# Hybrid decoder block on eight cores: probabilities scaled on VectorE and turned by transposes, output products moved behind half the merge, other depths of the weight queue

### What does this kernel compute?

```python
h = rmsnorm(x, norm_mix); proj = h @ w_in              # q, k, v, nsa gates, u, ga, gb
p = masked_softmax(q k^T)                              # selected and window branch
o = g0 * o_cmp + g1 * (p_s @ v_s) + g2 * (p_w @ v_w)   # y_a
y = real(C xs) + d * u; y = gelu(y); y_b = y * sigmoid(y @ w_glu)   # SSM branch
merged = sigmoid(ga) * (y_a @ w_proj_a) + sigmoid(gb) * (y_b @ w_proj_b)
x = x + merged @ w_out
up = causal_dwconv(rmsnorm(x) @ w_up); gate, val = split(up)
x = x + (silu(gate) * val) @ w_down
return rmsnorm(x, norm_final)
```

### What does the change do?

The step's probabilities are scaled in place (88x512) by the reciprocal of the sum and the gate, and turned by four transposes with the plain identity; the turn of the compressed probabilities is a transpose too. The SSM's output products and the gates G14 and G15 come after the attention half of the merge. In the order of weight buffers those freed by the attention (`pv_mm`) and by the output products (`y_mm`) are put right after G13 in place of G15. A load waits for the unit six places before it from G4 to UP2g and from UP20g on, and three places elsewhere. In the final norm the sum of squares is spread by one product with ones, the transposes run before the inverse root is known, ScalarE copies them with the norm's weight, and VectorE multiplies by the inverse root; a few products with ones (`FILL`) run before and between.

```diff
--- before.py
+++ after.py
@@ -74,8 +74,8 @@
 WIDE_AT = {name: n for n, name in enumerate(WIDE)}
 WRING = 3
 AHEAD = 3
-MANY = {n: 6 for n in range(INDEX["GLU0"], INDEX["UP2g"])}
-MANY |= {n: 4 for n in range(INDEX["UP12g"], INDEX["UP20g"])} | {n: 6 for n in range(INDEX["UP20g"], NU)}
+MANY = 6
+MANY_AT = set(range(INDEX["G4"], INDEX["UP2g"])) | set(range(INDEX["UP20g"], NU))
 
 WIDE_BANK = [0, 1, 2, 3, 5, 6, 7, 0]
 V_BANK = [1, 2]
@@ -87,6 +87,7 @@
 SCORE_BANK = [1, 2, 0]
 
 DN_BANK = 4
+FILL = 4
 
 GATE_BANK = [3, 4, 3, 4]
 
@@ -116,7 +117,7 @@
 N_LATE = _columns(LATE, [("gmix", KT), ("gffn", KT), ("gfin", KT), ("cw", 3 * 2 * UPC), ("cb", 2 * UPC)])
 
 
-GATES_IN = [[0, 1], [2], [3, 4], [5, 6], [7], [8], [9], [10, 11], [12], [13], [14], [15]]
+GATES_IN = [[0, 1], [2], [3, 4], [5, 6], [7], [8], [9], [10], [11], [12], [13], []]
 
 
 class Count:
@@ -314,7 +315,8 @@
         ps_in, pre_in, gmix_in, cst_in, late_in, pos_in, mask_in = (sem(n) for n in (
             "ps_in", "pre_in", "gmix_in", "cst_in", "late_in", "pos_in", "mask_in"))
         x_in = [sem(f"x_in{i}") for i in range(4)]
-        dn_mm, fsq_ok, yf_ok, fd_ok, fin_mm = (sem(n) for n in ("dn_mm", "fsq_ok", "yf_ok", "fd_ok", "fin_mm"))
+        dn_mm, fsq_ok, yf_ok, fd_ok, fin_mm, tg_ok = (sem(n) for n in (
+            "dn_mm", "fsq_ok", "yf_ok", "fd_ok", "fin_mm", "tg_ok"))
         pwa_ok, gps, fb_ok, trans_ok, tab_ok, mul_ok, sin_ok, add_ok = (sem(n) for n in (
             "pwa_ok", "gps", "fb_ok", "trans_ok", "tab_ok", "mul_ok", "sin_ok", "add_ok"))
         w_hi, w_lo, w_done = sem("w_hi"), sem("w_lo"), sem("w_done")
@@ -346,7 +348,8 @@
             return INDEX[name] + 1
 
 
-        TAB_, TREE_, PV_ = done("W1V3"), done("G5"), done("G15")
+        TAB_, TREE_, PV_ = done("W1V3"), done("G5"), done("G13")
+        PVS = 4
         raws = (208 * K - RAW) // (4 * K)
         spans = [(RAW + 4 * K * i, None) for i in range(raws)]
         spans += [(WH + 4 * K * (i % 2 * WRING + (i // 2 + 1) % WRING), (done(WIDE[i // 2 - WRING]), None))
@@ -403,7 +406,7 @@
                     if wait is not None:
                         sp.wait_ge(*wait)
                     if n >= AHEAD:
-                        before = place[n - MANY.get(n, AHEAD)]
+                        before = place[n - (MANY if n in MANY_AT else AHEAD)]
                         sp.wait_ge(w_in[before[0]], 16 * before[1])
                     sp.dma_start(slots[s][:], wst[n]).then_inc(w_in[s], 16)
 
@@ -755,7 +758,12 @@
             A.activation(sq2[:].rearrange("p a b -> p (a b)")[:, 0:512], psum(DN_BANK), ACT.Square,
                          accum_out=acc2[:, 1, 0:1]).then_inc(fsq_ok, 1)
             a.wait_ge(var2_ok, 2)
-            A.activation(nt[:, 1, 0:1], nt[:, 0, 0:1], ACT.Sqrt).then_inc(sd2_ok, 1)
+            A.activation(nt[:, 1, 0:OWN], nt[:, 0, 0:OWN], ACT.Sqrt).then_inc(sd2_ok, 1)
+            for o in range(KT):
+                if o % 4 == 0:
+                    a.wait_ge(fin_mm, o // 4 + 1)
+                A.activation(x1[:, o, 0:OWN], psum(5 + o // 4)[:, OWN * (o % 4):OWN * (o % 4) + OWN], ACT.Copy,
+                             scale=lt("gfin")[:, o:o + 1]).then_inc(tg_ok, 1)
 
         @block.tensor
         def _(pe):
@@ -983,8 +991,8 @@
                 if s >= 2:
                     pe.wait_ge(pt_ok, s - 1)
                 for kt in range(NQT):
-                    ins = M.matmul(psum(5 + s % 2)[:, QT * kt:QT * kt + QT], prob[:, s % PROBS, P * kt:P * kt + P],
-                                   diag[:, s % 2], start=True, stop=True)
+                    ins = M.transpose(psum(5 + s % 2)[:, QT * kt:QT * kt + QT], prob[:, s % PROBS, P * kt:P * kt + P],
+                                      c("ident")[0:QT, 0:QT])
                 ins.then_inc(pt_mm, 1)
 
             def values(m):
@@ -1030,12 +1038,9 @@
                 if s == 0:
                     pe.wait_ge(pc_ok, 1)
                     for i in range(NT):
-                        ins = M.matmul(psum(4)[0:NKV * NCP, QT * i:QT * i + QT],
-                                       pc[:, i].rearrange("p a b -> p (a b)"), c("ident")[0:QT, 0:QT],
-                                       start=True, stop=True)
+                        ins = M.transpose(psum(4)[0:NKV * NCP, QT * i:QT * i + QT],
+                                          pc[:, i].rearrange("p a b -> p (a b)"), c("ident")[0:QT, 0:QT])
                     ins.then_inc(pct_mm, 1)
-                if s == 4 * NT - 1:
-                    outputs()
                 turn(s)
                 if s == 3:
                     pe.wait_ge(vc_ok, NKV)
@@ -1050,6 +1055,9 @@
             pe.wait_ge(yt_ok, 1)
             for o in range(KT):
                 project(0, o, yT)
+            outputs()
+            for j in (14, 15):
+                gate(j)
             pe.wait_ge(yg_ok, 1)
             for n in range(NI):
                 ins = narrow(f"GLU{n // 2}", quarter(5, n), yg, 4, 4 * (n % 2), OT, OT - NQ)
@@ -1106,18 +1114,17 @@
             for k in DOWN[UPC // 2]:
                 down(k)
 
-            pe.wait_ge(fsq_ok, 1)
-            for to in range(2):
-                for part in range(2):
-                    ins = M.matmul(psum(7)[COLS[to], 0:1], c("ident")[:, COLS[part]], acc2[:, 1, 0:1],
-                                   start=(part == 0), stop=(part == 1))
-            ins.then_inc(ss2_mm, 1)
+            for i in range(FILL):
+                M.matmul(psum(3)[:, 0:P], ones[:], ones[:], start=True, stop=True)
+            pe.wait_ge(fd_ok, 2)
+            M.matmul(psum(7)[:, 0:OWN], ones[:], cvt[:, 0], start=True, stop=True).then_inc(ss2_mm, 1)
+            for i in range(FILL // 2):
+                M.matmul(psum(3)[:, 0:P], ones[:], ones[:], start=True, stop=True)
             pe.wait_ge(yf_ok, 1)
-            pe.wait_ge(fd_ok, 2)
             for o in range(KT):
                 half = COLS[o // 4]
-                ins = M.matmul(psum(5 + o // 4)[:, OWN * (o % 4):OWN * (o % 4) + OWN],
-                               mg[half, P * (o % 4):P * (o % 4) + P], cvt[half, 0], start=True, stop=True)
+                ins = M.transpose(psum(5 + o // 4)[:, OWN * (o % 4):OWN * (o % 4) + OWN],
+                                  mg[half, P * (o % 4):P * (o % 4) + P], c("ident")[half, half])
                 if o % 4 == 3:
                     ins.then_inc(fin_mm, 1)
 
@@ -1435,9 +1442,7 @@
                 v.wait_ge(e_ok, s + 1)
                 ts(sums, sums, 1e-30, ALU.max)
                 own.step(V.reciprocal(sums, sums))
-                if s >= 2:
-                    v.wait_ge(pt_mm, s - 1)
-                V.tensor_scalar(diag[:, s % 2], c("ident")[0:QT, 0:QT], sums, gt[:, i, 3 * kv + 1 + b:3 * kv + 2 + b],
+                V.tensor_scalar(prob[:, s % PROBS], prob[:, s % PROBS], sums, gt[:, i, 3 * kv + 1 + b:3 * kv + 2 + b],
                                 ALU.mult, ALU.mult).then_inc(dg_ok, 1)
 
             pc8 = pc[:].rearrange("p a b c -> p (a b) c")
@@ -1472,12 +1477,12 @@
                 if s == 4:
                     first_block()
 
+            v.wait_ge(pv_mm, PVS)
+            V.tensor_copy(yT[:, 0:QR], psum(7)[:, 0:QR]).then_inc(yt_ok, 1)
             v.wait_ge(y_mm, 1)
             for i in range(NI):
                 V.scalar_tensor_tensor(out=yg[:, OT * i:OT * i + OT], in0=uown[:, i, TC:UW], scalar=pr("d")[:, i:i + 1],
                                        in1=psum(0)[:, OT * i:OT * i + OT], op0=ALU.mult, op1=ALU.add).then_inc(y_ok, 1)
-            v.wait_ge(pv_mm, 4)
-            V.tensor_copy(yT[:, 0:QR], psum(7)[:, 0:QR]).then_inc(yt_ok, 1)
             v.wait_ge(sg_ok, 1)
             V.tensor_tensor(rows(yb, NI), rows(yg, NI, OT)[:, :, OT - NQ:OT], sgl[:], ALU.mult).then_inc(yb_ok, 1)
 
@@ -1537,17 +1542,16 @@
             gated(UPC // 2 - 1)
 
             v.wait_ge(fsq_ok, 1)
+            for half in COLS:
+                V.tensor_scalar(cvt[half, 0], c("ident")[half, half], acc2[half, 1, 0:1], None, ALU.mult).then_inc(fd_ok, 1)
             V.tensor_copy(mg[:, 0:512], psum(DN_BANK)).then_inc(yf_ok, 1)
             v.wait_ge(ss2_mm, 2)
-            n_ = [nt[:, i, 0:1] for i in range(4)]
-            inverse_rms(n_[2], psum(7)[:, 0:1], n_[0], n_[1], n_[3], (var2_ok, 2), (sd2_ok, 2))
-            for half in COLS:
-                V.tensor_scalar(cvt[half, 0], c("ident")[half, half], n_[2][half], None, ALU.mult).then_inc(fd_ok, 1)
+            n_ = [nt[:, i, 0:OWN] for i in range(4)]
+            inverse_rms(n_[2], psum(7)[:, 0:OWN], n_[0], n_[1], n_[3], (var2_ok, 2), (sd2_ok, 2))
             for h in range(2):
-                v.wait_ge(fin_mm, h + 1)
-                V.tensor_tensor(xf[:, 4 * h:4 * h + 4], psum(5 + h)[:, 0:4 * OWN].rearrange("p (a b) -> p a b", a=4),
-                                lt("gfin")[:, 4 * h:4 * h + 4].unsqueeze(2).to_broadcast([P, 4, OWN]),
-                                ALU.mult).then_inc(fin_ok, 1)
+                v.wait_ge(tg_ok, 4 * h + 4)
```

(2 more changed lines are left out.)

### Where does the old version spend its time?

The page is one execution under the profiler, slowest core; times in us unless marked ns, Lnnn a source line. Parts: engine busy times, 40 slices in busy tenths (PEclk is TensorE's granted clock), DMA queues, the critical chain, the costliest instruction groups (busy, mean ns, idle before and its releaser), DMA issues.

```text
span 270.9 us, 9066 instructions; the slowest of 8 cores (263.7 to 270.9 us)
## 1 busy us (share of the span) xinstructions
PE 237.5 (88%) x3935; PEld 197.2 (73%) x3935; DVE 155.4 (57%) x413; ACT 92.2 (34%) x207; POOL 63.0 (23%) x119
## 2 busy tenths in 40 slices
PE   8999799999997897899999996879779789876864
PEld 8888588889987675776768786879658667665623
DVE  0656898999999669994423100335734446443522
ACT  2789619524951974132324242002000000000030
POOL 0017701408997000007999000000000000000000
PEclk9999999999999999999999997999959999999995
DMA  6996998999988899999987598887999999998001
GB/s 142 299 329 223 303 267 290 273 257 274 322 275 289 249 298 270 329 340 347 337 269 276 161 269 272 289 271 259 306 312 307 337 317 304 344 312 336 4 0 39
DMA packets 21914, 72.44 MB, mean 267 GB/s; under 512 B 2587, under 2 KB 5147, under 8 KB 21875
## 3 DMA queue, kind: packets, MB, share of 16 engines
q1 hardware_dynamic: 21587, 71.85, 82.4%
q10 hardware_dynamic: 288, 0.03, 0.1%
HBM read 70.54 MB, written 1.33 MB: 265 GB/s over the span
## 4 chain that ended last, share of the span: by engine, by line
PE 73%; issue 8%; ACT 5%; DMA 5%; POOL 4%; DVE 3%; SPq 1%; DVEq 0%; POOLq 0%
PE bank L1070 19%; PE bank L795 12%; PE bank L1086 7%; PE bank L986 5%; DMA x<-in_xT 5%; PE bank L767 4%; PE bank L765 4%; PE bank L978 4%; PE bank L766 4%; PE bank L826 3%; PE bank L994 3%; PE bank L873 1%; ACT ttab L687 1%; POOL x L474 1%; POOL x L155 1%
## 5 line engine op out<-in xcount | busy, mean ns | idle before, releaser
L1070 PEld LDWEIGHTS bank<-h,w 128*64 128x64 f32 x1408 | 46.3, 140 | 18.0 <-issue 17.2
L1070 PE MATMUL bank<-h,w 128*64 128x66 f32 x1408 | 47.0, 225 | 12.8 <-issue 12.1
L795 PEld LDWEIGHTS bank<-hn,w 128*64 128x64 f32 x640 | 20.4, 137 | 9.1 <-issue 8.7
L752 ACT ACTIVATE sl<-cv 128x128 f32<-128x128 f32 x11 | 3.4, 310 | 66.7 <-DVE cv L1532 66.7
L765 PE MATMUL bank<-hh,wh 128*128 128x512 f32 x64 | 25.6, 400 | 0.4 <-DVE hl L1152 0.4
L767 PE MATMUL bank<-hh,wl 128*128 128x512 f32 x64 | 25.0, 390 | 0.0
L766 PE MATMUL bank<-hl,wh 128*128 128x512 f32 x64 | 24.9, 389 | 0.0
L795 PE MATMUL bank<-hn,w 128*64 128x66 f32 x640 | 22.5, 223 | 1.5 <-issue 1.5
L1086 PE MATMUL bank<-w,gg 128*64 128x512 f32 x88 | 22.8, 632 | 1.1 <-DVE gg L1512 1.1
L1518 DVE TENSOR_TENSOR raw<-bank,nt 128x264 f32<-128x264 f32 x11 | 4.8, 432 | 32.8 <-PE bank L1070 32.7
L158 POOL TENSOR_TENSOR tmpg<-xo,mul 128x128 f32<-128x128 f32 x24 | 9.1, 406 | 37.3 <-DVE xo L1419 36.7
(11 more groups left out here) (253 smaller groups left out, 463.2 us busy)
## 6 DMA issues: line engine op xcount, KB each, us to landing
w<-in_wst SPq DMA_DIRECT2D x122, 512.0 KB, 6.9
x<-in_xT SPq DMA_DIRECT2D x4, 512.0 KB, 10.3
uo<-uo_scr SPq DMA_DIRECT2D x8, 156.0 KB, 7.4
pre<-in_pre SPq DMA_DIRECT2D x1, 1010.0 KB, 9.7
u_scr<-uraw SPq DMA_DIRECT2D x1, 880.0 KB, 6.0
uc<-u_scr SPq DMA_DIRECT2D x1, 880.0 KB, 10.8
mask<-in_mask SPq DMA_DIRECT2D x1, 528.0 KB
cst<-in_cst SPq DMA_DIRECT2D x1, 327.5 KB, 13.9
```

The source lines that it names most:

```text
L795: ins = M.matmul(out[cols, 0:NQ], w[:, first + k, cols], x_[:, step * k + at:step * k + at + NQ], start=(k == 0), stop=(k == n - 1), skip_ ...
L1070: ins = M.matmul(out[cols, 0:NQ], w[:, k, cols], x_[:, NQ * k:NQ * k + NQ], start=(k == 0), stop=(k == KT - 1), skip_group_check=True)
```

### How long did it take before?

| busy, slowest core | us | share |
|---|---|---|
| TensorE | 237.5 | 88% |
| VectorE | 155.4 | 57% |
| ScalarE | 92.2 | 34% |
| GpSimd | 63.0 | 23% |

### What was expected?

TensorE was taken to bound the kernel where the change acts (busy 42.6 of 45 us from 105 to 150). The terms 6.9 - 0.5 - 1.5 + 1.8 gave 6.7 us less: predicted 268.3 us, range 265.3 to 272.3.

### What happened to the run time?

Faster: a run takes 0.82% less time than it did.

The changed kernel takes 271.81 us (median of 20 runs, 270.19 to 274.38), the kernel before in the same comparison 274.21 us (20 runs). The ratio is 0.9918, 95% interval 0.9897 to 0.9939: about 2.25 us less. Forecast were 6.7 us less, 265.3 to 272.3 for the time; the absolute time fell into the range, the gain is a third of the forecast.

What follows compares the result with a forecast made beforehand.

Steps and rivals of the forecast that it cites:

- The loads lead by over 20 units and end 11 us before TensorE, so I hold it unlikely: Weight stream: reason given for holding unlikely that it idles and makes the MLP wait, at 277 us; slower had 0.06.
- the way to the other side: Weight stream: three buffers wait for the output products, stream ends some 4 us later, MLP waits: 277 us; slower had 0.06.
- 6.9 for the turns: Attention: transposes replace products in twelve turns of probabilities, 6.6 us off the path, and the compressed turn gives 0.3 more.
- 0.5 for VectorE: Attention: VectorE scales 88x512 instead of 88x88; 0.5 us lost, for the last turn, which loses its covering gate.
- 1.5 for the waits in the merge: Merge: products of the SSM's gate wait for yg, and the sigmoids come later; 1.5 us against the change for both.
- Waits without a releaser: MLP: TensorE's 12.1 us taken not as weight waits; fewer loads under way could change it a microsecond or so either way.
- only move: Attention and merge: output products (1.28 us) and two gates (about 2.1) are moved, with no gain or loss of their own.
- The final norm: Tail: 16 products, 2.85 us, become eight transposes, about 1 us; eight small ScalarE copies come in; 1.8 us back.

### Why was the prediction wrong in size, and right in direction?

**The main cause of the small gain** is that the weight stream could not follow. TensorE came to the MLP 5.5 us sooner in the mean of the cores (96.9 + 82.4 against 99.0 + 74.8 us), while the change made the stream later: with three loads on the way instead of four its DMA share from 200 to 240 us fell from 0.98 to 0.88. The MLP's products waited 9.8 us for weights where they had waited for none, and the MLP took 85.4 us instead of 80.1. With the old depths of the queue put back in the changed kernel, and nothing else, those waits fell to 0.7 us, the MLP to 80.9 us and the kernel to 0.9749 of the time before (0.9678 to 0.982), against 0.9918 for the change as it is: 4.6 us of 271.8. The granted clock is not the reason: in the MLP it was 0.94 before, 0.97 in the changed kernel and 0.93 with the old depths.

Against the forecast gain of 6.7 us the attention and the merge brought 2.7 us more than they were put at and the final norm 0.2 less, while the MLP and the stretch before the chunk sums, both put at nothing, took 5.3 and 2.1: 1.8 us of span are left. So the direction came out right partly by luck, since an error to the good side covered more than a third of those to the bad one.

**The pause of the stream was a second part.** The loads into the three buffers that the output products free stood 5.5 us in the mean (0.7 us before), and nothing behind them could start. Letting the four buffers of the attention go first, with the new depths, gave 0.9819 (0.9757 to 0.9881). Which of the two parts is the larger, these intervals leave open. But with the old depths the pause stayed at 5 to 7 us and TensorE waited only 0.7 us for weights, and the move alone, with a pause of 9.8 us, made the kernel no slower (0.9941, 0.9882 to 0.9999). This fits a pause that costs only when the stream has no margin left behind it.

**The step that failed** is "The loads lead by over 20 units and end 11 us before TensorE, so I hold it unlikely". The prediction named the mechanism as the way to the other side (three buffers wait for the output products, the stream idles, and with three loads on the way instead of four the MLP waits), priced it at 277 us, and left it out of the sum; fewer loads on the way were to change the MLP's other waits by a microsecond or so. But a margin of 11 us is what the kernel before had. TensorE came to the MLP 5.5 us sooner, and from 145 to 240 us the stream moved 2.3 MB less, by an estimate 7 us at its 320 GB/s: 12.5 us together, more than the margin. The gain of one engine and the delay of the other had to be set against the same margin. It was no matter of all or nothing: part of the gain went, not all.

**The attention and the merge** were put at 4.9 us (6.9 for the turns, less 0.5 for VectorE and 1.5 for the waits in the merge) and brought 7.6. From the start of one turn to the next work it is 0.45 us instead of 1.05, so 12 turns are 7.2 us. VectorE's scaling of 88x512 took 620 ns in the mean instead of 406 ns for the diagonal; no turn waited for it, but GpSimd's chain, which takes its state from VectorE, ended 1.7 us later after the chunk sums (53.2 against 51.5), and TensorE stood 0.9 us in the mean for it. Of the 1.5 us in the merge 0.9 showed: the wait ahead of the SSM half grew from 0.9 to 1.8 us on every core, while the products of the SSM's gate did not wait for their input. Waits without a releaser fell by 1.2 us in this stretch; the last 1.0 us of the 7.6 is not assigned.

**That the output products and two gates "only move"** was the second error, one that the sum hid: the move was priced only as a cost of 1.5 us. With the turns alone changed and the old order the kernel was no faster at all, 1.0041 (0.9989 to 1.0092), since TensorE stood 6.0 us in the mean for GpSimd's state ahead of the output products, and its granted clock fell to 0.50 meanwhile. The move puts 4 us of projections in that place and leaves 0.5 to 1.6 us of the wait. This could be read in the kernel before: GpSimd's chain ended 1.9 to 3.1 us before TensorE needed it, less than the 6.6 us to be saved.

**Six loads on the way before the attention** were not priced. They lengthened the stalls without a releaser ahead of the chunk sums from 1.7 to 3.0 us; with three put back there they were 1.6 us. That is 1.3 of the 2.1 us by which the chunk sums began later. The rest is not assigned: in the five kernels with three loads there the chunk sums began at 96.9 to 98.3 us, in the three with six at 99.0 to 100.2.

**The final norm** was put at 1.8 us and gave 1.6: transposes of 0.47 us in place of products of 2.85 us, with eight ScalarE copies of 1.75 us new on the path. No run isolates its parts, the products with ones among them.

**Waits without a releaser** in the MLP were taken not to be waits for weights. That held: in the kernel before they are 10.1 us in the mean and no wait is for weights. Several stand 127 to 128 products apart, in mid-unit, and the profile's queue of instructions moved 0.49 MB in 30 packets, 16 KB each. By the Trainium skill, "Runtime: NRT & Kernel Launch", section "Instruction fetch mechanics", an engine's code comes as a stream in blocks of 16 KiB, 256 instructions, the cost of which is mostly hidden. The block agrees with the trace, since 128 products and their 128 weight loads make 256; that the cost is hidden does not, if these waits are the engine's code coming late. No run isolated them, so this stays a reading of the trace.

### What carries over to other kernels?

When one engine is made faster, read first what else ends close behind it: here GpSimd's chain within 3 us and a weight stream with 11 us of margin. A gain larger than such a distance is cut to it, or to less where the wait costs the clock, and changes that ride along (a shallower queue, a buffer that is freed later in the order of loads) spend the same margin, so they are to be summed together and not one by one. Loads issued in order stand behind the one whose buffer is free last; put the buffers in the order in which they really come free.

### What did the runs show of the hardware?

- A turn of four f32 products with a diagonal took eight instructions and 1.05 us; four transposes took four and 0.45 us. The Trainium skill, "TensorE: Matmul & The Clock Gate", section "Terms", puts the transpose mode for FP32 at four times faster; here it was 2.3 times (1.05 / 0.45) for 88x128 tiles, and this measurement decides.
- With three loads of 512 KB on the way the DMA share from 200 to 240 us, in the MLP, was 0.88 to 0.90 (three kernels), with four, and six behind UP20g, 0.98 to 0.99 (five kernels). More is not better everywhere: from 100 to 145 us it was 0.94 to 0.96 with three and 0.87 to 0.91 with six, where the queue stood longer for a buffer.
- After a stand of 3.2 to 6.9 us TensorE ran at its lower clock level (0.50 granted on core 0): 64 products of 72 columns took 2.17 us instead of 1.28.
- Where TensorE waits less for weights, it mostly stands longer without a releaser: 9.8 and 4.8 us in the changed kernel's MLP, 2.4 and 8.8 with four loads in its middle, 0.7 and 9.3 with all old depths, 0 and 10.1 before. It is no exchange one for one: 7.2 and 3.0 with three loads from G4 to G15, 3.5 and 4.1 with the attention's buffers first.
